# The last part of the modulation, conditioned around the turn from the output projection to the query projection

**Profile.** How to read it: one execution, slowest core, us unless ns; L and a number is a source line. 1 busy time by engine, 2 the same in 40 slices (tenths; PEclk the granted TensorE clock), 3 DMA queues, 4 the chain that set the end, 5 groups by cost and what they waited for, 6 DMA issues and landing times.

```text
span 3013.6 us, 42952 instructions
## 1 busy us (share of the span) xinstructions
PE 2577.6 (86%) x14564; PEld 2031.1 (67%) x14564; DVE 2243.4 (74%) x4297; ACT 1269.3 (42%) x2320; POOL 1287.0 (43%) x970
## 2 busy tenths in 40 slices
PE   4997889747999999999959888982679999999997
PEld 2665654346888888878746666431578888888886
DVE  2155467587999999989933545557869999999998
ACT  2342322245555545545423334211645455555454
POOL 2534530066444444444345354201754454444442
PEclk7999899889999999999979999996999999999998
DMA  9744457757999999999756533773579999999995
GB/s 291 273 168 161 147 185 267 239 161 226 361 374 370 376 354 377 371 360 369 299 177 214 196 133 126 253 244 111 165 278 373 353 379 357 376 358 370 352 378 208
DMA packets 263388, 838.55 MB, mean 278 GB/s; under 512 B 35104, under 2 KB 106464, under 8 KB 226144
## 3 DMA queue, kind: packets, MB, share of 16 engines
q1 hardware_dynamic: 185856, 564.74, 53.2%
q0 software_dynamic: 73728, 268.47, 22.2%
q10 hardware_dynamic: 3680, 3.98, 0.4%
HBM read 800.90 MB, written 35.75 MB: 278 GB/s over the span
## 4 chain that ended last, share of the span: by engine, by line
issue 37%; DVE 29%; DMA 12%; POOL 10%; DVEq 6%; ACT 2%; PE 1%; POOLq 1%; ACTq 0%; SPq 0%
DMA raw<-in_experts 11%; POOL wlo L735 9%; DVE wlo L2097 8%; DVE u L1861 7%; DVEq L2145 5%; DVE u L1690 4%; DVE u L2117 4%; DVE u L2133 4%; ACT whi L1085 1%; PE acc L1232 1%; DVEq L2123 1%; DVE u L2120 1%; PE aux L1582 0%; DMA gmat<-u 0%; DVE u L1806 0%
## 5 line engine op out<-in xcount | busy, mean ns | idle before, releaser
L741 POOL DMA_INDIRECT u<-in_u_rows,rowid x256 | 476.6, 1862 | 891.6 <-DVE u L1861 712.8
L2097 DVE TENSOR_TENSOR wlo<-raw,whi 128x1024 fp32r<-128x1024 f32 x512 | 624.9, 1221 | 111.1 <-ACT whi L1085 75.6
L1596 PE MATMUL aux<-lt_hi,whi 128*128 128x256 f32 x2048 | 603.9, 295 | 71.4 <-DVE wlo L2097 69.6
L1085 ACT ACTIVATE whi<-raw 128x1024 fp32r<-128x1024 f32 x512 | 536.5, 1049 | 149.0 <-DMA raw<-in_experts 148.4
L1596 PE MATMUL aux<-lt_hi,wlo 128*128 128x256 f32 x2048 | 583.9, 285 | 0.0
L1596 PE MATMUL aux<-lt_lo,whi 128*128 128x256 f32 x2048 | 583.6, 285 | 0.0
L735 POOL TENSOR_TENSOR wlo<-raw,whi 128x1024 fp32r<-128x1024 f32 x144 | 349.9, 2438 | 382.9 <-ACT whi L905 382.9
L1596 PEld LDWEIGHTS aux<-lt_hi,whi 128*128 128x128 f32 x2048 | 395.4, 193 | 141.2 <-DVE wlo L2097 122.2
L1608 PE MATMUL acc<-whi,bt_hi 128*128 128x512 f32 x1024 | 403.3, 394 | 4.9 <-DVE bt_lo L2142 4.8
L1608 PE MATMUL acc<-wlo,bt_hi 128*128 128x512 f32 x1024 | 402.2, 393 | 0.0
L1608 PE MATMUL acc<-whi,bt_lo 128*128 128x512 f32 x1024 | 398.9, 390 | 0.0
(11 more groups left out here) (214 smaller groups left out, 3739.9 us busy)
## 6 DMA issues: line engine op xcount, KB each, us to landing
raw<-in_experts SPq DMA_DIRECT2D x256, 1024.0 KB
u<-in_w_ada SPq DMA_DIRECT2D x64, 512.0 KB, 4.9
gmat<-u SPq DMA_DIRECT2D x32, 896.0 KB, 4.7
z<-gmat SPq DMA_DIRECT2D x28, 1024.0 KB, 8.5
raw<-in_w_gate SPq DMA_DIRECT2D x24, 1024.0 KB, 7.0
raw<-in_w_gate SPq DMA_DIRECT2D x48, 512.0 KB, 4.5
raw<-in_w_ada SPq DMA_DIRECT2D x32, 512.0 KB, 5.9
raw<-in_w_in SPq DMA_DIRECT2D x16, 1024.0 KB, 7.8
```

The costliest lines, as they stand in the source:

```text
L741: pool.indirect_dma_start(UROWS[:, j % UBUF, :], None, a["u_rows"], bass.IndirectOffsetOnAxis(ap=ROWID[:, j:j + 1], axis=0))\
L1085: act.activation(whi[:, i % SLOTS], raw[:, i % SLOTS], ACT.Copy).then_inc(expert_hi, 1)
L1596: mm = pe.matmul(b[:, 0:TS], w[:, slot, c * P:(c + 1) * P], x[:, c, :], start=(c == 0 and i == 0), stop=(c == KC - 1 and i == 2))
L2097: dve.tensor_tensor(wlo[:, i % SLOTS], raw[:, i % SLOTS], whi[:, i % SLOTS].bitcast(F32), ALU.subtract)\
```

**Timings so far.**

| what | value |
|---|---|
| median of three runs | 3023.77 us (3013.27 to 3029.26) |
| profiled execution, its own time | 3015.82 us |
| its span | 3013.6 us |
| TensorE busy / VectorE busy | 86% / 74% |
| ScalarE busy / GpSimd busy | 42% / 43% |
| mean granted TensorE clock | 0.943 |
| a pair of gate weights (1024 KB, x24), median from issue to landing | 7.0 us |
| a piece of the modulation (512 KB, x64), the same | 4.9 us |

**Computes.**

```python
def adaln(cvec, w_ada, b_ada):
    m = jax.nn.silu(cvec) @ w_ada + b_ada
    return [t[:, None, :] for t in jnp.split(m, 6, axis=-1)]

def trunk_layer(...):
    shift1, scale1, gate1, shift2, scale2, gate2 = adaln(cvec, w_ada, b_ada)
    h = rmsnorm(x, g_attn) * (1 + scale1) + shift1
    ...
    x = x + gate1 * ((gf * branch_f + ga * branch_a + gp * branch_p) @ w_out)
    h2 = rmsnorm(x, g_ffn) * (1 + scale2) + shift2
    x = x + gate2 * peer_ffn(h2, peer_wq, peer_keys, peer_u, peer_v)
```

**Change tried.** Part 5 leaves the pass `ga`. Its pieces 0 to 4 are conditioned in one go between the output pass and the turning for the query, and pieces 5 to 7 behind the query's units 0 to 2. Pieces 0 to 4 are loaded ahead of weight pairs of the output pass, 5 to 7 ahead of pairs `U_Q + 2` and `U_Q + 4`. The pieces have five slots for four. The part's turning, its sum on VectorE, and the columns and rows of gate 2 move to the second half of the query pass.

```diff
--- before.py
+++ after.py
@@ -78,14 +78,20 @@
 
 
 ADA_AT = {}
-for _p, _u in ((2, U_IN + KC), (3, U_GF), (4, U_GP), (5, U_GA)):
+for _p, _u in ((2, U_IN + KC), (3, U_GF), (4, U_GP)):
     for _k in range(KC):
         ADA_AT[_u + _k] = (_p, _k)
-ADA_ORDER = sorted(ADA_AT)
-
-MODS_AT = {U_GF + 3: ("ada", 2), U_GF + 6: ("gate", 0), U_GP + 3: ("ada", 3), U_GA + 3: ("ada", 4), U_WA + 2: ("ada", 5)}
+
+
+TURN_PARTS = 5
+for _k in range(TURN_PARTS, KC):
+    ADA_AT[U_Q + _k - TURN_PARTS] = (5, _k)
+ADA_ORDER = [ADA_AT[_u] for _u in sorted(ADA_AT) if _u < U_OUT] + [(5, _k) for _k in range(KC)]
+TURN_LOADS = {U_OUT: (0, 1), U_OUT + 2: (2, 3), U_OUT + 4: (4,)}
+
+MODS_AT = {U_GF + 3: ("ada", 2), U_GF + 6: ("gate", 0), U_GP + 3: ("ada", 3), U_GA + 3: ("ada", 4)}
 EARLY = 2
-ADA_SLOTS = 4
+ADA_SLOTS = 5
 
 
 STEPS = HEADS * NB
@@ -147,8 +153,10 @@
         for s, blocks in (("s", NB), ("p", 1)):
             for name, u0, _ in PASSES:
                 passed((s, l, name), blocks, "a" if name in BY_ACT_PASSES else "v", name == "out")
-                if s == "s" and u0 in ADA_AT:
+                if s == "s" and u0 in ADA_AT and ADA_AT[u0][1] == 0:
                     modulated(l, ADA_AT[u0][:1])
+                if s == "s" and name == "out":
+                    modulated(l, (5,))
         if l + 1 < DEPTH:
             modulated(l + 1, range(EARLY))
         passed(("s", l, "v"), NB, "v", True)
@@ -173,9 +181,10 @@
                 small("v", (kind, l, i))
             small("v", *[("bs", l) + x for i in (0, 1) for x in BESIDE[2 * (u - U_GF) + i]])
         small("v", *[("ms", l, k) for k in range(KC)])
+        small("v", *[("h2s", l, k) for k in range(KC)])
+        small("v", ("ada", l, 5))
+        small("a", *[("qs", l, j) for j in range(4)])
         small("v", ("gate", l, 1))
-        small("v", *[("h2s", l, k) for k in range(KC)])
-        small("a", *[("qs", l, j) for j in range(4)])
         small("a", *[("ss", l, 0, t, q) for t in range(NB) for q in range(2)])
         small("a", *[("qs", l, j) for j in range(4, 8)])
         small("a", *[("ss", l, 1, t, q) for t in range(NB) for q in range(2)])
@@ -548,14 +557,18 @@
                             sp.wait_ge(ada_used, EARLY * KC - 2 + u)
                         for s in (0, 1):
                             if u - 2 + s in ADA_AT:
-                                part_of_modulation(u - 2 + s)
+                                part_of_modulation(*ADA_AT[u - 2 + s])
+                        for k in TURN_LOADS.get(u, ()):
+                            part_of_modulation(5, k)
                         sp.dma_start(raw[:, u % SLOTS:u % SLOTS + 2, :], source(i)).then_inc(pair_landed[u // 2 % 2], 16)
 
-                def part_of_modulation(u):
-
-                    (p, k), i = ADA_AT[u], ADA_ORDER.index(u)
-                    if l or i >= ADA_SLOTS:
+                def part_of_modulation(p, k):
+
+                    i = ADA_ORDER.index((p, k))
+                    if i >= ADA_SLOTS:
                         sp.wait_ge(part_used, l * len(ADA_ORDER) + i + 1 - ADA_SLOTS)
+                    elif l:
+                        sp.wait_ge(part_used, l * len(ADA_ORDER))
                     v = a["w_ada"][bass.ds(l, 1)].rearrange("o (k p) n -> p (o k) n", p=P)
                     sp.dma_start(ADA[:, i % ADA_SLOTS, :], v[:, k, p * D:(p + 1) * D]).then_inc(part_landed[i % ADA_SLOTS], 16)
 
@@ -939,13 +952,16 @@
                         if kind == "s":
                             exps(j)
 
+                    if u in (U_WF, U_WP):
+                        modulation(l, 3 + (U_WF, U_WP).index(u))
                     if u in (U_WF, U_WP, U_WA):
-                        modulation(l, 3 + (U_WF, U_WP, U_WA).index(u))
                         sigmoid((U_WF, U_WP, U_WA).index(u))
                 for u in range(U_OUT + 2, U_Q + KC + 2):
                     if u == U_Q + 4:
                         squares(2 * l + 1)
                     hi(u)
+                    if u == U_Q + 6:
+                        modulation(l, 5)
                 hi(U_Q + KC + 2)
                 passed("s", "q0", z(0))
                 act.drain().then_inc(pq_ready, 1)
@@ -1253,9 +1269,14 @@
 
                     (pe.drain() if last else mm).then_inc(unit_used, 1)
                     if u in ADA_AT:
-                        i = ADA_ORDER.index(u)
-                        pe.wait_ge(part_landed[i % ADA_SLOTS], 16 * (l * (len(ADA_ORDER) // ADA_SLOTS) + i // ADA_SLOTS + 1))
-                        conditioned(l, *ADA_AT[u], ADA[:, i % ADA_SLOTS, :], part_used)
+                        part_conditioned(*ADA_AT[u])
+
+                def part_conditioned(p, k):
+
+                    i = ADA_ORDER.index((p, k))
+                    pe.wait_ge(part_landed[i % ADA_SLOTS],
+                               16 * (l * len(range(i % ADA_SLOTS, len(ADA_ORDER), ADA_SLOTS)) + i // ADA_SLOTS + 1))
+                    conditioned(l, p, k, ADA[:, i % ADA_SLOTS, :], part_used)
 
 
                 def turn_prompt(kind, src):
@@ -1442,7 +1463,8 @@
 
                 turned_pass("ms", M, lambda k: pe.wait_ge(m_ready, l * 2 + k // 4 + 1) if k % 4 == 0 else None,
                             U_OUT, ACC_USE["s", l, "out"], KC)
-                gate_columns(1)
+                for k in range(TURN_PARTS):
+                    part_conditioned(5, k)
                 turned_pass("h2s", XN, xn(2), U_Q, ACC_USE["s", l, "q0"], 2 * KC)
 
                 def query(j):
@@ -1465,6 +1487,10 @@
 
 
                 for k in range(KC):
+                    if k == 1:
+                        turned(l, 5)
+                    if k == 4:
+                        gate_columns(1)
                     if k == 2:
                         pe.wait_ge(pq_ready, l * 2 + 1)
                     if k in (2, 3):
@@ -1979,9 +2005,11 @@
                 dve.wait_ge(gate1_landed, l * 16 + 16)
                 residual(ACC_USE["s", l, "out"], GATE1, XTMP)
                 dve.sem_inc(out_done, 1)
-                gate_rows_of(1)
                 normalise(2 * l + 1)
                 columns("h2s", HRAW, modulate(1))
+                modulation(l, 5)
+                gate_rows_of(1)
+
                 def top_keys(t, m):
 
                     dve.wait_ge(scores_ready, l * (2 * NB) + m * NB + t + 1)
```

**Effect.** The edit hardly moved the run time (+0.45%).

The changed kernel takes 3034.36 us (median of 20 runs, 3027.91 to 3050.53); the kernel before takes 3021.61 us over 20 runs beside it. The ratio is 1.0045, interval 1.0032 to 1.0058: slower by 12.75 us.

A forecast was written before the change was run, and what follows sets the result against it. TensorE was taken to set the pace except at the output-to-query turn. 2 x (8.6 - 4.4 + 2.1) = +12.6 us, rounded down a little for the extra slot, gave 3034 us, range 3017 to 3046.

The forecast's parts named there:

- The main cause: Turn from output to query pass: late weights of query units 2 and 3 delay TensorE's resumption by 8.6 us per layer.
- The steps inside the 8.6 us: At that turn: slots wait until about 328.7, weights land near 336, low parts done 342.3, TensorE resumes near 345.4.
- The chain through two in-order programs: At the turn, ScalarE rounds and GpSimd takes both late units' low parts before squares and root; about 3.1 us follow.
- The gain in the attention-gate pass: Taking all eight pieces out of this pass gives TensorE back 8 x 0.55 = 4.4 us in each layer.
- three pieces on the query's first units: Query pass: these pieces cost about 2.1 us per layer, 0.55 each, the first longer at a half clock.
- The slots' own gain: Gate passes: the extra slot removes some piece waits, so the sum is rounded down a little, to 3034 us.
- The strongest way to the other side: At the turn: weights ready with the squares, hole unchanged, 2 x 2.3 us and a warmer clock gained, 3016 us.
- 2 x 2.3 us: Net gain of moving the work, 2.3 us per layer: 4.4 us back less about 2.1 us on the query.
- The five pieces in the hole: Between output pass and query turning: five pieces need some 3 us of TensorE's 9.3 us idle time and are free.

**Why the prediction was right.**

The predicted 3034 us was met (3034.36), and the cause it gave is the one that the runs show: the weights of query units 2 and 3 leave SyncE too late, and the reciprocal root stands behind them. Not every term had its right size, and one was half of what it measured.

- **The main cause, forecast: the loads come late and hold the root.** Pieces 5 and 6 stand in SyncE's queue ahead of the weights of query units 2 and 3 and wait until pieces 0 and 1 have been used. SyncE waited 14.0 us for that, issued the weights 1.83 us after the end of the output pass instead of 7.1 us ahead of it, and they landed at 332.64. ScalarE and GpSimd work their programs in order and have both units' high and low parts ahead of the squares and the root. TensorE's hole between output and query grew from 9.84 to 18.48 us in layer 0 and from 9.60 to 18.67 in layer 1, by 8.6 and 9.1 us, where 8.6 us per layer were forecast. With the weights issued ahead of the two pieces the holes were 9.70 and 9.80 us and the ratio to the kernel before 0.9995, against 1.0045.
- **The steps inside the 8.6 us.** Counted from the end of the output pass, the prediction had pieces 0 and 1 used after 1.7 us and the weights there after 9; measured were an issue after 1.83 and a landing after 9.80, as issue to landing took 7.97 us and not 7. From landing to TensorE's first turning it had 9.4 us; measured were 8.68, as the two low parts took 4.65 us and not 5.1. The two errors cancel. (336 + 1.1 + 5.1 is 342.2 and not 342.3, which changes nothing.)
- **The two parts of the delay.** With the wait for the slots kept and the pieces issued behind the weights, the hole was 15.84 us. The wait is worth about 6 us, the 1 MB in front 2.6.
- **The chain through two in-order programs, forecast.** With the squares and the root put ahead of the high and low parts of the two late units, and the weights just as late, the hole was 7.26 us and the ratio to the kernel before 0.9959.
- **The gain in the attention-gate pass, nearly the right size.** 8 x 0.55 us were forecast; the distance of two units fell by 0.56 us (5.93 to 5.37). From the start of that pass to the end of the output pass TensorE gained 5.2 us in layer 0 (behind by 1.04 us at 234.14, ahead by 4.16 at 322.84). This also holds the turning of the part, 0.76 us, that moved on to the query, and about 0.8 us at the start of the pass, where four multiplies followed each other in 0.43 us before and in 0.23 us after.
- **The term that was too small: three pieces on the query's first units were to cost about 2.1 us per layer.** From the first turning to the prompt's turning behind the last score TensorE took 69.58 us in layer 0 (341.32 to 410.90) and 65.09 before (336.84 to 401.93): 4.5 us more, twice the term, and 4.1 in layer 1. The first four units hold 3.35 of the 4.5: the distance from unit 0 to 1 rose from 4.71 to 6.13 us, from 1 to 2 from 2.98 to 3.69, from 2 to 3 from 2.98 to 3.97, and 0.25 us after that. The piece alone is 0.55; in unit 0 all twelve multiplies ran at the half clock, where eight had before, and the last piece carries the closing of its sum. The remaining 1.1 us come with the part's turning and the gate's columns, which the sum had left out on this side.
- **The slots' own gain: the waits went, the time did not come.** The prediction took 2.4 us off (3023.77 + 12.6 is 3036.4, and it said 3034), because a fifth slot removes waits for pieces in the gate passes. Between 60 and 300 us SyncE waited 55.5 us for pieces' slots before and 2.5 us after (29.5 + 26.0, then 1.5 + 1.0). TensorE got nothing from it in layer 0: it was behind by 0.52 us at the first turning of the input pass (51.85 before, 52.37 after) and by 1.04 us at 234.14. No run has the slots alone.
- **Why the sum came out.** In the two traces layer 0 lost -4.16 + 8.64 + 4.49 = 8.97 us up to the prompt's turning. Layer 1 lost 6.1 from the second half of its input pass to the same point: -7.1 up to the output's end, +9.1 in the hole, +4.1 after it; the first half of that input pass, which the change does not touch, gained 2.0 and is not counted. Together 15 us (13 with that gain), within the interval of 10 to 18 us (0.32% to 0.58%) and above the forecast 12.6. The query cost 8.6 us where 4.2 were forecast; the stretches up to the output's end gained 11.3 where 8.8 were. That the time was met to 0.4 us is luck: these errors partly cancel, the kernel before has a median of 3021.61 us over 20 runs where the prediction started from 3023.77, the 2.4 us taken off happen to make up for that, and runs of one kernel scatter over 20 us. The two profiled executions lie 21.5 us apart; some 10 of these lie in the experts of layer 0, which the change does not touch.
- **The strongest way to the other side** assumed weights ready with the squares, the hole as it was, 2 x 2.3 us gained and a warmer clock, 3016 us. With the weights issued ahead of the pieces the hole was as it was, and the ratio 0.9995 (0.9977 to 1.0012). That leaves 3016 us, a ratio of 0.9974, just outside; the 2 x 2.3 us alone stay possible. The five pieces in the hole are free, as forecast (2.34 us), but in layer 0 the gate pass and the output pass together gave 4.2 to 5.2 us back and the query took 4.5.

**What to carry to other kernels.**

A load that waits for a buffer also holds every load behind it in its queue. Before putting one ahead of weights, ask when its buffer comes free and what the next load feeds. Then ask what else the consumers of that load do behind it in their own programs: here weights that TensorE needed only much later held the reciprocal root, because the root stood behind their rounding. Of two cures the order of those programs measured better (ratio 0.9959, 0.9938 to 0.9980) than the earlier load (0.9995, 0.9977 to 1.0012), though the intervals just touch. The kernel before with that same order was not run, so it stays open how much of the gain over it is due to the moved part at all.

**What was not expected.**

**A quieter GpSimd shortens the residual.** In the changed kernel GpSimd stood idle while VectorE added the residual (`x<-x,u`), and the adds got shorter. First the kernel before, then the one after, timelines of VectorE:

```profile
329.54 2.06 DVE L1974 TENSOR_TENSOR x<-x,u 128x512 f32<-128x512 f32 x1
```

```profile
322.80 0.68 DVE L2000 TENSOR_TENSOR x<-x,u 128x512 f32<-128x512 f32 x1
...
324.17 0.68 DVE L2000 TENSOR_TENSOR x<-x,u 128x512 f32<-128x512 f32 x1
```

The first two adds of 128x512 take 0.68 us each with GpSimd idle, and 1.89 and 2.06 us beside GpSimd's subtractions of 2.4 us. So the residual was complete 4.2 us after the output pass (327.03) instead of 6.8 (333.78). With the weights issued ahead of the pieces GpSimd was busy again, and the adds took 1.74 and 2.07 us; with the squares and the root first it was idle, and they took 0.68. This accounts for the hole of 7.26 us in that last kernel against 9.84 before: its squares began 2.08 us after the output pass (321.48) and not 4.67 (331.67), 2.59 us sooner, and the hole is 2.58 us shorter. The multiplies of the same size that read the accumulator stayed at 0.69 us in both. The Trainium skill, "SBUF — State Buffer", section "Who interferes with whom", says that a VectorE instruction with two SBUF inputs contends with a GpSimd one that reads SBUF, and one with a single SBUF input, outside the two-port performance modes, does not; the trace agrees, with 2.06 against 0.68 us for the first and 0.69 us for the second.

**A little work in the hole keeps no clock.** Granted clock and busy time in stretches of layer 0 after (columns: stretch, its length, busy time of PE, PEld, DVE, ACT, POOL, then the clock, the DMA share, GB/s):

```profile
302.00:327.00 25.00, 23.18 (x135) 17.72 (x133) 14.49 (x23) 6.37 (x6) 14.38 (x6) 1.00 0.21 65
327.00:341.00 14.00, 0.00 (x0) 0.00 (x0) 1.30 (x3) 4.19 (x6) 6.40 (x6) 0.59 0.85 318
```

In the idle stretch the clock fell to a mean of 0.59, and the multiplies of query unit 0 then followed each other in about 0.43 us, the lower level of 1.2 GHz (0.23 us at 2.4 GHz): all twelve in layer 0 and eleven in layer 1. Before, after 9.32 and 9.07 us of idleness, eight and ten did. Even with squares and root first, where only 4.66 and 4.65 us were idle behind the pieces, seven and twelve did. The count scatters from 7 to 12 and does not follow the length of the idleness, but no kernel kept the higher level. The Trainium skill, "TensorE: Matmul & The Clock Gate", section "Part 1: The HAM clock gate", says "the default state is throttled, and activity releases the throttle"; the trace agrees, as every query unit 0 behind a hole began at the lower level and the multiplies reached the higher one while TensorE worked on.
